# A mixture-of-experts decoder layer: shorter routing chain, index sums in two places, first ring requests by halves, end worked by halves

**Profile.** The page is one execution under the profiler, slowest core; times in us unless marked ns, Lnnn a source line. Parts: engine busy times, 40 slices in busy tenths (PEclk is TensorE's granted clock), DMA queues, the critical chain, the costliest instruction groups (busy, mean ns, idle before and its releaser), DMA issues.

```text
span 655.3 us, 7271 instructions
## 1 busy us (share of the span) xinstructions
PE 581.6 (89%) x2784; PEld 334.6 (51%) x2784; DVE 298.4 (46%) x575; ACT 154.6 (24%) x336; POOL 96.9 (15%) x136
## 2 busy tenths in 40 slices
PE   2699799999999999999999989998888787978992
PEld 0444486877666667754788734342333232323332
DVE  0228986446566564248424574232222212135257
ACT  3024022244334433242103211121111111111110
POOL 2022241079200000000001021111101101010100
PEclk9799899999999999999999899999988989798998
DMA  8994944321763305160754852999999999999864
GB/s 309 400 355 189 335 157 161 129 78 51 275 239 130 129 27 231 31 226 2 323 211 204 307 212 93 393 424 420 420 420 422 418 423 420 419 420 420 368 254 169
DMA packets 41496, 173.82 MB, mean 265 GB/s; under 512 B 6268, under 2 KB 6332, under 8 KB 28660
## 3 DMA queue, kind: packets, MB, share of 16 engines
q1 hardware_dynamic: 34128, 159.40, 61.3%
q0 software_dynamic: 5744, 12.84, 5.4%
q10 hardware_dynamic: 1588, 1.10, 0.5%
HBM read 165.36 MB, written 15.74 MB: 276 GB/s over the span
## 4 chain that ended last, share of the span: by engine, by line
PE 70%; issue 10%; DMA 9%; DVE 6%; POOL 3%; ACTq 1%; ACT 0%; DVEq 0%; POOLq 0%; SPq 0%
PE bank L913 17%; PE bank L947 8%; PE bank L636 5%; PE bank L638 5%; PE bank L637 5%; PE bank L726 4%; POOL ss L1888 3%; DMA late<-in_w_in_dram 3%; PE bank L898 3%; DMA qkg<-in_k_norm_dram 2%; PE bank L818 2%; PE bank L820 2%; PE bank L819 2%; PE bank L758 2%; DMA hT<-xn_scratch,gidx 2%
## 5 line engine op out<-in xcount | busy, mean ns | idle before, releaser
L913 PE MATMUL bank<-arena,hT 128*64 128x512 f32 x352 | 87.7, 643 | 17.1 <-issue 17.0
L636 PE MATMUL bank<-hT_high,w_in_parts 128*128 128x512 f32 x160 | 66.2, 414 | 0.0
L1632 DVE SCALAR_TENSOR_TENSOR g1b<-g1b,bank 128x256 f32<-128x256 f32 x16 | 6.7, 421 | 127.9 <-ACT g1b L1202 127.8
L638 PE MATMUL bank<-hT_high,w_in_parts 128*128 128x512 f32 x160 | 62.7, 392 | 0.0
L637 PE MATMUL bank<-hT_low,w_in_parts 128*128 128x512 f32 x160 | 62.4, 390 | 0.0
L913 PEld LDWEIGHTS bank<-arena,hT 128*64 128x64 f32 x352 | 27.2, 146 | 66.8 <-issue 65.6
L913 PE MATMUL bank<-late,hT 128*64 128x512 f32 x160 | 40.8, 657 | 11.3 <-issue 11.3
L947 PE MATMUL bank<-arena,g1b 128*64 128x512 f32 x176 | 40.2, 598 | 0.0
L1919 POOL DMA_INDIRECT hT<-xn_scratch,gidx x16 | 18.0, 1123 | 147.1 <-PE bank L898 109.4
L1208 ACT COPY g1b<-bank 128x256 f32<-128x256 f32 x16 | 6.0, 372 | 127.0 <-PE bank L931 127.0
L1379 DVE TENSOR_REDUCE st<-bank 128x2 f32<-128x256 f32 (+3 forms) x16 | 13.2, 824 | 45.1 <-PE bank L662 45.1
(11 more groups left out here) (291 smaller groups left out, 955.9 us busy)
## 6 DMA issues: line engine op xcount, KB each, us to landing
arena<-in_w_dram SPq DMA_DIRECT2D x66, 1024.0 KB, 22.5
late<-in_w_dram SPq DMA_DIRECT2D x30, 1024.0 KB
late<-in_w_ada_dram SPq DMA_DIRECT2D x6, 2048.0 KB, 13.0
arena<-in_w_ada_dram SPq DMA_DIRECT2D x5, 2048.0 KB, 9.2
arena<-in_w_in_dram SPq DMA_DIRECT2D x4, 2048.0 KB, 10.9
late<-in_w_in_dram SPq DMA_DIRECT2D x4, 2048.0 KB, 16.5
y_scratch<-arena POOLq DMA_DIRECT2D x1, 4096.0 KB, 17.8
late<-in_w_out_dram SPq DMA_DIRECT2D x2, 2048.0 KB, 7.7
```

Of the source, the lines that this page charges most:

```text
L636: mm(bank[:, b, :], wH[:, b, k, :], hH[:, k, :], start=k == 0, stop=False)
L638: last = mm(bank[:, b, :], wL[:, b, k, :], hH[:, k, :], start=False, stop=k == 7)
L913: last = mm(bank[SLOTS * x:SLOTS * (x + 1), 2 + q % 2, :].rearrange("p (w f) -> p w f", w=2), xgT[q % 2][:, k, SLOTS * x:SLOTS * (x + 1)], ...
```

**Starting point.**

- timed, median of 3 runs: 662.64 us (660.18 to 663.32)
- the profiled execution's own time: 657.14 us
- its span in the profile: 655.3 us
- TensorE busy (PE): 581.6 us, 89%
- VectorE busy (DVE): 298.4 us, 46%
- ScalarE busy (ACT): 154.6 us, 24%
- GpSimd busy (POOL): 96.9 us, 15%
- HBM read, written: 165.36 MB, 15.74 MB
- granted TensorE clock, mean: 0.964 of full speed

**Task.**

```python
def hier_moe(h, w_router_g, b_router_g, w_router_e, b_router_e, w1, w3, w2):
    t = h.reshape(T, D)                                   # T = 512, D = 1024
    g_prob = jax.nn.softmax(t @ w_router_g + b_router_g, axis=-1)
    g_top, g_idx = lax.top_k(g_prob, 1)                   # one group of 4
    e_logits = (t @ w_router_e + b_router_e).reshape(T, 4, 8)
    e_in = jnp.take_along_axis(e_logits, g_idx[:, :, None], axis=1)[:, 0]
    e_top, e_idx = lax.top_k(e_in, 2)                     # two experts in it
    e_w = jax.nn.softmax(e_top, axis=-1) * g_top
    expert_id = g_idx * 8 + e_idx
    combine = jnp.einsum('tk,tke->te', e_w, jax.nn.one_hot(expert_id, 32)).reshape(T, 4, 8)
    out = jnp.zeros((T, D))
    for g in range(4):                                    # hidden width F = 256
        a = jnp.einsum('td,edf->tef', t, w1[g])
        b = jnp.einsum('td,edf->tef', t, w3[g])
        hid = jax.nn.silu(a) * b * combine[:, g, :, None]
        out = out + jnp.einsum('tef,efd->td', hid, w2[g])
    return out

# in the layer, after the mixer:
h = modulate(rmsnorm(x, norm2[l]), sh2, sc2)
x = x + g2[:, None, :] * hier_moe(h, ...)
```

**Modification.**

- The routing chain: the ranks are read straight from PSUM; the copies cnt and rk (used later) come after the first one_hot. A second table of token numbers, tokb, carries an offset of minus 4096, so one operation makes the gather index of the two sums.
- Index groups: pairs 0 and 1; pairs 2 and 3, summed ahead of the first gate_up; pairs 4 to 15, summed inside the second gate_up instead of the first.
- Sync queue: w2 of expert 5 no longer waits for the sums. Experts 6 and 7 are asked for by halves of the contraction, the first half when the first gate_up has passed its middle (ab_half), the second when it is done; their w2 after the first down.
- VectorE modulates the first gathered pair ahead of the softmax weights.
- down works one half of the output columns after the other, in every pair. At the end VectorE adds one stored tile instead of two before it drains the last pair, and does that by halves; TensorE spreads by halves.

In the diff some hunks are left out: declarations, and hs, which moves to two tiles of its own inside g1b.

```diff
         xn = MG.rearrange("p (t d) -> p t d", t=TT)
         xn2 = hT[:, :, :].rearrange("p a b -> p (a b)").rearrange("p (t d) -> p t d", t=TT)
         h2T = probs[:, :, :, :].rearrange("p a b c -> p (a b c)").rearrange("p (u k t) -> p u k t", u=2, k=KT)
-        IDX_GROUPS = [range(0, 2), range(2, PAIRS)]
-        idx_bank = lambda g: bank[:, (2, 7)[g], :]
+        IDX_GROUPS = [range(0, 2), range(2, 4), range(4, PAIRS)]
+        idx_bank = lambda g: bank[:, (2, 2, 7)[g], :]
         HT = hT[:, :, :].rearrange("p a b -> p (a b)")
         PR = probs[:, :, :, :].rearrange("p a b c -> p (a b c)")
...
         xgT = [carve(HT, 3072, KT, P), carve(HT, 2048, KT, P)]
         place = []
         for qs, starts in zip(IDX_GROUPS, ([HT[:, 3072 + 128 * t:] for t in range(TT)],
-                                           [PR[:, 1024:], acc[:, 1, :], late[:, 10240:], late[:, 11264:]])):
+                                           [HT[:, 3584 + 128 * t:] for t in range(TT)],
+                                           [PR[:, 1024:], acc[:, 1, :], PR[:, 0:], g1b[:, :]])):
             e_ = 2 * len(qs)
             place.append([b[:, 0:e_ * SLOTS // 2].bitcast(BF16).rearrange("p (e s) -> p e s", e=e_) for b in starts])
         c32 = carve(PR, 1024, KT, 32)
...
                 sp.dma_start(w13[s][:, 0].rearrange("p k f -> p (k f)"), w1_v[e]).then_inc(w13_loaded[s], 16)
                 sp.dma_start(w13[s][:, 1].rearrange("p k f -> p (k f)"), w3_v[e]).then_inc(w13_loaded[s], 16)
+            def load13_half(e, s, half):
+
+                n = KT * F // 2
+                for w, src in enumerate((w1_v, w3_v)):
+                    dst = w13[s][:, w].rearrange("p k f -> p (k f)")[:, n * half:n * (half + 1)]
+                    sp.dma_start(dst, src[e][:, n * half:n * (half + 1)]).then_inc(
+                        w13_loaded[s] if half else w13_first, 16)
+
             def load2(e, s):
                 sp.dma_start(w2s[s].rearrange("p k n -> p (k n)"), w2_v[e]).then_inc(w2_loaded[s], 16)
...
             load2(2, 2)
             load2(4, 4)
             load13(5, 5)
-            sp.wait_ge(idx_psum, 2)
             load2(5, 5)
-            for e in range(RING, E, 2):
+            for half in range(2):
+                sp.wait_ge(*((ab_done, 1) if half else (ab_half, 1)))
+                for j in range(2):
+                    load13_half(RING + j, j, half)
+            sp.wait_ge(y_done, 1)
+            for j in range(2):
+                load2(RING + j, j)
+            for e in range(RING + 2, E, 2):
                 load_pair(e)
             def overflow(b):
...
                     h2_transposes(t - 1)
                 if t >= 2:
                     router(t - 2)
-            keep_warm(3, 7)
+            keep_warm(2, 7)
             h2_transposes(TT - 1)
             router(TT - 2)
             router(TT - 1)
-            keep_warm(6, 5)
+            keep_warm(5, 5)
             pe.wait_ge(mask_ready, 1)
...
                 pe.wait_ge(place_ready, g + 1)
                 for q in pairs or IDX_GROUPS[g]:
-                    for c, rhs in ((0, tokc[:, :, :]), (2, oh2b[:, :, 2 * q:2 * q + 2])):
+                    for c, rhs in ((0, tokb[:, :, :]), (2, oh2b[:, :, 2 * q:2 * q + 2])):
                         for t in range(TT):
                             e = 2 * (q - IDX_GROUPS[g][0])
                             lhs = place[g][t][:, e:e + 2, :].rearrange("p e s -> p (e s)")
...
             keep_warm(2, 5)
             slot_sums(0)
-            keep_warm(7, 5)
+            keep_warm(3, 5)
+            slot_sums(1)
+            keep_warm(4, 5)
             def gather_transposes(q):
...
             def gate_up(q):
                 slots = [(2 * q + x) % RING for x in range(2)]
+                if q == RING // 2:
+                    pe.wait_ge(w13_first, 64)
                 for s in slots:
                     pe.wait_ge(w13_loaded[s], 32 * (2 * q // RING + 1))
                 pe.wait_ge(xgT_ready, q + 1)
...
                         last = mm(bank[SLOTS * x:SLOTS * (x + 1), 2 + q % 2, :].rearrange("p (w f) -> p w f", w=2),
                                   xgT[q % 2][:, k, SLOTS * x:SLOTS * (x + 1)], w13[s][:, :, k, :],
                                   start=k == 0, stop=k == KT - 1)
-                    if q == 0 and k == 2:
+                    if q == 0 and k == KT // 2 - 1:
+                        last.then_inc(ab_half, 1)
                         gather_transposes(1)
-                    if q == 0 and k in (3, 5, 6):
-
-                        i = 5 * ((k - 3) // 2 + k // 6)
-                        slot_sums(1, IDX_GROUPS[1][i:i + 5])
+                    if q == 1 and k < 3:
+
+                        slot_sums(2, IDX_GROUPS[2][4 * k:4 * k + 4])
                     if 1 <= q < PAIRS - 1 and k == 3:
                         hidden_transposes(q - 1)
                 last.then_inc(ab_done, 1)
...
                 slots = [(2 * q + x) % RING for x in range(2)]
                 pe.wait_ge(hid_ready, q + 1)
+                if q == 0:
+                    pe.wait_ge(sidx_ready, len(IDX_GROUPS))
                 for s in slots:
                     pe.wait_ge(w2_loaded[s], 16 * (2 * q // RING + 1))
                 if q >= 1:
                     pe.wait_ge(y_drained, q)
-                for ft in range(FT):
-                    for h in range(2):
+                for h in range(2):
+                    for ft in range(FT):
                         for x, s in enumerate(slots):
                             last = mm(bank[SLOTS * x:SLOTS * (x + 1), 6 + h, :],
                                       hidT[:, q % 2, ft, SLOTS * x:SLOTS * (x + 1)],
                                       w2s[s][:, ft, CH * h:CH * (h + 1)], start=ft == 0, stop=ft == FT - 1)
+                    if h == 0 and q == PAIRS - 1:
+                        last.then_inc(y_half, 1)
                 last.then_inc(y_done, 1)
             def step(q):
...
             keep_warm(2, 5)
             all_pairs(step, near_end=lambda: counts.append(overflow_count(pe)))
             pe.wait_ge(spreadT_ready, 1)
+            pe.wait_ge(yL_ready, 1)
+            for n in range(2):
+                spread(STORED, n)
             hidden_transposes(PAIRS - 1)
-            pe.wait_ge(yL_ready, 1)
-            for n in range(4):
+            spread(STORED, 2)
+            down(PAIRS - 1)
+            for n in range(3, 6):
                 spread(STORED, n)
-            down(PAIRS - 1)
-            for n in range(4, 6):
-                spread(STORED, n)
-            pe.wait_ge(y_last, 2)
-            for n in range(6, 8):
-                spread(STORED, n)
-            for n in range(2 * TT):
-                if n % TT == 0:
-                    pe.wait_ge(yL_ready, 2 + n // TT)
-                spread(PAIRS - 1, n)
+            for h in range(2):
+                pe.wait_ge(y_last, h + 1)
+                spread(STORED, 6 + h)
+                pe.wait_ge(yL_ready, 2 + h)
+                for n in range(TT * h, TT * (h + 1)):
+                    spread(PAIRS - 1, n)
             def overflow(b):
                 pe.wait_ge(x_place, b + 1)
...
             link(v.tensor_tensor(maskf, oh1, oh2, ALU.add))
             dve.wait_ge(rank_ready, 1)
-            link(v.tensor_copy(cnt, bank[:, 7, 128:160]))
-            link(v.tensor_copy(rk.rearrange("p t e -> p (t e)"), bank[:, 7, 0:TT * E]))
-            link(v.scalar_tensor_tensor(out=rm.rearrange("p t e -> p (t e)"), in0=rk.rearrange("p t e -> p (t e)"),
+            ranks = bank[:, 7, 0:TT * E].rearrange("p (t e) -> p t e", t=TT)
+            link(v.scalar_tensor_tensor(out=rm.rearrange("p t e -> p (t e)"), in0=bank[:, 7, 0:TT * E],
                                         scalar=1.0, in1=maskf.rearrange("p t e -> p (t e)"),
                                         op0=ALU.add, op1=ALU.mult))
             dve.wait_ge(xn2_stored, 16 * TT)
...
                 a, b = IDX_GROUPS[g][0], IDX_GROUPS[g][-1] + 1
                 dve.wait_ge(idx_psum, g + 1)
                 link(v.tensor_copy(slotv[:, a:b, :], idx_bank(g)[:, 4 * a:4 * b].rearrange("p (q c) -> p q c", c=4)))
-                dst, tmp = tokg[:, a:b], tok1[:, a:b]
-                link(v.tensor_tensor(tmp, slotv[:, a:b, 0], slotv[:, a:b, 1], ALU.add))
-                link(v.tensor_scalar(dst, tmp, 0.0, float(OUT_OF_BOUNDS), ALU.is_equal, ALU.mult))
-                link(v.scalar_tensor_tensor(out=dst, in0=dst, scalar=-1.0, in1=tmp, op0=ALU.add, op1=ALU.add))
-                v.tensor_copy(gidx[:, a:b], tokg[:, a:b]).then_inc(idx_ready, 1)
+                v.scalar_tensor_tensor(out=gidx[:, a:b], in0=slotv[:, a:b, 0], scalar=float(OUT_OF_BOUNDS),
+                                       in1=slotv[:, a:b, 1], op0=ALU.add, op1=ALU.add).then_inc(idx_ready, 1)
+                link(v.scalar_tensor_tensor(out=tokg[:, a:b], in0=slotv[:, a:b, 0], scalar=float(OUT_OF_BOUNDS),
+                                            in1=slotv[:, a:b, 1], op0=ALU.add, op1=ALU.add))
```

(71 more changed lines are left out.)

**Predicted.** The weight stream was taken to set the time from the first reused ring slot on. A 2.0 us earlier first down product plus 0.5 us at the end made 2.5 us: 660.1 us, range 656.0 to 663.0.

**Effect.** New time over old: 0.9956, so close to no change.

The time falls to 658.12 us (median of 20 runs, 652.82 to 661.78), beside 661.09 us for the kernel before (20 runs, 657.65 to 663.93): ratio 0.9956, 95% interval 0.9936 to 0.9975, or 2.9 us less. The profiled execution took 655.80 us (before: 657.14).

The account below looks back on a forecast made before the run.

Parts of the forecast that it names:

- the front: Stages up to the first down product: shorter routing chain and no third-gather wait, less late one-hot work, bring it 2.0 us earlier.
- the end: Adding and storing the last rows: halves save the short wait ahead of the first output addition, about 0.5 us.
- The weight stream hangs on the first down product: Weight requests after experts 6 and 7's w1 and w3 wait for that product; its shift, 2.0 us, carries to the end.
- Asking for halves of experts 6 and 7 some 9 us earlier only makes a pause: Weight requests around the first gate_up: asked for some 9 us earlier, transfers only pause; the next request awaits the down product.
- two copies (0.55 us): Routing chain ahead of the first gather: two linked copies leave it, about 0.55 us with their links.
- three index operations (0.6 us): Routing chain ahead of the first gather: three linked index operations of about 0.2 us each leave it, 0.6 us.
- TensorE's wait of 1.2 us for the gather of the third pair: After the second gate_up: third gather, issued long before with the second index group, no longer causes a 1.1 to 1.2 us wait.
- The 0.3 us that the prediction took off for late one-hot work: Bulk one-hot work ends just as the interleaved index sums want it; 0.3 us taken off the gain.

**Why the prediction was right in its mechanism and total, and wrong in two terms.**

**Main cause.** The kernel is faster because the first down product ends earlier, and with it comes the request from which the weight stream runs without a gap. With the front changed (the routing chain, the index sums, fewer busy-keeping products and the early w2 of expert 5), and the requests for experts 6 and 7 and the end left as before, the kernel took 656.51 us beside 660.01 (ratio 0.9946, interval 0.9916 to 0.9977). That is as much as the whole change (0.9956, interval 0.9936 to 0.9975). Its first down product was read out by VectorE (drained) 3.05 us earlier, counted from the last scaling of x ahead of the router (50.70 against 53.75 us). A delay of 8.6 us put ahead of that product in the changed kernel cost 8.8 us. No run takes the parts of the front apart; their shares are read from the traces below. Nor does a single trace hand the shift on exactly: from that draining to the end the traces take 235.6 to 238.1 us (231.9 where the requests were put in another order), so that the shift reaches the end rests on the medians and on the delay.

**The weight stream hangs on the first down product: right.** Besides the delay, the reverse shows it: asking for w1 and w3 of experts 8 and 9 before the requests that wait for the down product took away most of the pause in the transfers, and 3.6 us more (653.15 us, ratio 0.9902, interval 0.9877 to 0.9926). In the steady part, from 440 us on, the stream moves 420 GB/s at a DMA share of 1.01 to 1.02 in every trace here, and no stretch of 60 us goes beyond 421, so time lost at the start of the stream was not made up by a higher rate. The Trainium skill, "DMA: Bandwidth & Descriptors", section "Where 436 GB/s comes from", puts the ceiling of the ports at 435.2 GB/s; the 420 measured lies just below it.

**Asking for halves of experts 6 and 7 some 9 us earlier only makes a pause: right on the new front.** In the changed kernel they are asked for 10.4 us earlier (395.02 against 405.39 us), nothing is transferred from 411 to 417 us, and whole requests with the old end did no worse (0.9946). On the old front the early requests did move something else: with them and the new end alone, the third gather was in place when the second gate_up ended, and the first down product came 1.03 us earlier (657.55 us, ratio 0.9968, interval 0.9939 to 0.9997). The same wait is removed by the earlier indices, so the two parts don't add up.

**The front, forecast at 2.0 us: too small, by a term that was left out.** The prediction counted two copies (0.55 us) and three index operations (0.6 us) that leave the chain to the first gather, and both are there: from the first operation on the ranks to the gather index it takes 2.67 us instead of 3.75. It left out that the change also issues one busy-keeping product less (it only keeps TensorE's clock up, in two records of 0.43 us each at full clock) ahead of the last transposes of the router, and one less ahead of the rank sums. The first had held TensorE when its input was ready: the logits come 0.85 us earlier (6.57 against 7.42 us after the scaling). Ahead of the ranks VectorE's idle time falls from 0.98 to 0.27 us, so the gather index comes 2.65 us earlier, not 1.15.

This last part, 0.7 us, hangs on the clock. In the trace before, the granted clock was at half from about 372.8 to 376 us, and the busy-keeping products ended at 379.3 us, 0.8 us after the mask of chosen experts that the rank sums wait for. By the full-clock records of the trace after (ten in 4.56 us) all twelve would have ended at an estimated 377.7 us, ahead of the mask, and held nothing up. In the trace after, TensorE waited 1.66 us for the mask.

TensorE's wait of 1.2 us for the gather of the third pair went, as forecast. The 0.3 us that the prediction took off for late one-hot work was about right: in the trace after, TensorE waits 0.42 us for it ahead of the index sums in the second gate_up. Part is lost again: the first gather takes 6.04 us instead of 5.54, while weights still arrive at 340 GB/s from 385 to 388 us (11 GB/s before, when w2 of expert 5 came later). In the four traces with the new front and the clock at 1.00 in the second gate_up, the first down product was drained 3.0 to 3.5 us earlier than before, once the added delay is taken off.

**In the profiled execution of the change the shift of the first down product was 0.64 us only.** TensorE's granted clock was at half for 6.8 us in the second gate_up, where the index sums stand between its products. The prediction had no term for this. The four other traces with the new front had the clock at 1.00 there, three of them with the same order of work on TensorE up to that point, so it is not in every execution; how often it comes, and how much of the spread of 652.82 to 661.78 us it makes, stays open.

**The end, forecast at 0.5 us: not found.** The prediction expected the halves to save the wait ahead of the first output addition. That wait falls from 0.36 to 0.17 us only, and VectorE's other work there is moved, not removed. From the first addition of stored rows to the end the trace takes 21.35 us after and 21.5 before; in other traces with the new end it took up to 23.1 us, with the old end 22.6. Counted from VectorE's last product of hidden values, which comes before any stored row is added, the end takes 22.5 and 23.5 us in the two traces with the old order and 22.9 to 23.2 in the five with the new, so no gain shows. The total came out close to the forecast (2.9 against 2.5 us) partly by luck: the front was taken too small and the end too large.

**What to carry to other kernels.**

When transfers set the pace, look for the last request that starts the unbroken stream and for the event that releases it: one queue works its requests in program order, so a request that could go is held by the one ahead of it that waits (3.6 us here). Bringing a transfer forward without its successor made a pause here, not a gain. Products that only keep an engine busy have a price when the input they bridge to arrives early (0.85 us here for one product); count them whenever a chain is made shorter.

**What was not expected of the hardware.**

Three traces with the same order of work on TensorE through the second gate_up held the granted clock at 1.00 there, and a fourth, that of the change, fell to 0.50 from about 403.9 to 410.7 us. Ahead of the fall TensorE had been idle for 0.4 us at 400.5 and had then done 32 sums of two columns in 0.9 us, one step of gate_up in 1.0 and 32 more sums in 0.9; the three others did the same after the same idle time. The first down product came 2.4 to 2.9 us later than in the traces without the fall (53.11 against 50.2 to 50.7 us after the scaling, the added delay taken off).

The clock also fell to 0.50 for over 3 us among the busy-keeping products ahead of the rank sums, with TensorE busy throughout, in both traces with the old front and in three of the five with the new. Of the two traces without that early fall, one is that of the change, which fell later, and the other fell at neither place. What decides it stays open.

The Trainium skill, "TensorE: Matmul & The Clock Gate", "Part 1: The HAM clock gate", names two states of the clock, 1.2 and 2.4 GHz, and the windows here agree, at 0.50 and 1.00. Its section "Terms" reckons the penalty as the time at the low clock multiplied by the share of clock pulses that are held back, which is one half at 1.2 GHz. By that the 6.8 us would be an estimated 3.4 us, and the traces show 2.4 to 2.9.

The stages ahead of the change began up to 3.2 us apart in the seven traces, as much as the whole gain: the last scaling of x came at 365.0 to 365.2 us in four of them and at 368.0 to 368.3 in three. Single spans could not have shown the gain.
